# Delta rule: matrices held by their two diagonal blocks of 64 and multiplied block by block

### Which function is being tuned?

```python
def chunk_gated_delta_rule(q, k, v, g, beta):
    ...
    gc = jnp.cumsum(g.reshape(B, NC, C, H).transpose(0, 3, 1, 2), axis=-1)
    ...
    decay = jnp.exp(jnp.where(lower_incl, gc[..., :, None] - gc[..., None, :], -jnp.inf))
    a_mat = jnp.where(strict_lower, jnp.einsum("bhncd,bhnsd->bhncs", k_beta, kc) * decay, 0.0)
    lhs = a_mat + jnp.eye(C, dtype=a_mat.dtype)
    rhs = jnp.concatenate([v_beta, k_beta * jnp.exp(gc)[..., None]], axis=-1)
    sol = lax.linalg.triangular_solve(lhs, rhs, left_side=True, lower=True, unit_diagonal=True)
    u, w = sol[..., :DV], sol[..., DV:]
    qk = jnp.einsum("bhncd,bhnsd->bhncs", qc, kc) * decay
    ...
```

### What does the change do?

The blocks on the diagonal are kept side by side: a head takes 64 columns instead of 128, with one block on partitions 0 to 63 and the other on 64 to 127; four heads take 256 columns. The tables `strict`, `lev`, `lev0t` are stored so, and `ident2` and `cum2` added; the third layer's table is 384 columns smaller. Every VectorE, ScalarE and GpSimd operation on these matrices has 256 columns. `four` is replaced by `blocks`, eight 64 x 64 x 64 matmuls, in `dn_first` and `dn_second`; `dn_apply` writes its second product into two banks, one for each block, and copies it by two ScalarE instructions. `dn_at` turns by matmuls with the identity in place of transposes. `dn_aq` uses one bank for four heads.

```diff
-def fourth(s, tt):
-    return bc(s[:, 4 * tt:4 * tt + 4].unsqueeze(2), [P, 4, P])
+def fourth(s, tt, n=P):
+    return bc(s[:, 4 * tt:4 * tt + 4].unsqueeze(2), [P, 4, n])
+
+def heads_of(t):
+    return bc(t.unsqueeze(1), [P, 4, 64])
...
+BLOCKS = (slice(0, 64), slice(64, 128))
...
-    c.ring = [[c.Er[:, 0, :], c.Er[:, 1, :]], [c.ST, c.SKVf]]
+    c.ring = [[t[:, 0:SEQ] for t in pair] for pair in ((c.Er[:, 0, :], c.Er[:, 1, :]), (c.ST, c.SKVf))]
...
     def dn_first(c, n, tt, r):
...
-        s.activation(c.Ar[:, tt, :], K.bank[4 + r % 4], ACT.Copy).then_inc(c.S["tx"], 1)
+        s.activation(c.Ar[:, tt, :], K.bank[4 + r % 4][:, 0:SEQ], ACT.Copy).then_inc(c.S["tx"], 1)
...
     def dn_apply(c, tt, rs):
-        W.wait_ge(S["rot"], rs[1] + 1)
+        W.wait_ge(S["rot"], rs[2] + 1)
         W.wait_ge(S["rot"], at["first", 4, tt] + 1)
-        s.activation(c.Er[:, tt, :], K.bank[4 + rs[1] % 4], ACT.Copy).then_inc(c.S["ap_a"], 1)
+        for x in range(2):
+            t = s.activation(h4(c.Er[:, tt, :])[:, :, 64 * x:64 * x + 64], h4(K.bank[4 + rs[1 + x] % 4][:, 0:SEQ]), ACT.Copy)
+        t.then_inc(c.S["ap_a"], 1)
...
     def dn_at(c, tt, r):
-        q, idb = h4(c.T[:, tt, :]), bc(K.ident.unsqueeze(1), [P, 4, P])
-        W.wait_ge(c.S["aq"], 8)
+        q, idb = h4(c.T[:, tt, :]), heads_of(c.tab["ident2"])
+        W.wait_ge(c.S["aq"], 4)
         W.wait_ge(c.S["at"], tt + 1)
-        v.tensor_tensor(q, h4(c.Ar[:, tt, :]), bc(c.tab["lev0t"].unsqueeze(1), [P, 4, P]), ALU.mult).then_inc(S["v_own"], 1)
+        v.tensor_tensor(q, h4(c.Ar[:, tt, :]), heads_of(c.tab["lev0t"]), ALU.mult).then_inc(S["v_own"], 1)
...
-            v.tensor_tensor(T, T, K.bank[4 + rs[0] % 4], ALU.subtract).then_inc(c.S["T"], 1)
+            v.tensor_tensor(T, T, K.bank[4 + rs[0] % 4][:, 0:SEQ], ALU.subtract).then_inc(c.S["T"], 1)
...
+    def blocks(o, left, right):
+        for h in range(4):
+            q = slice(64 * h, 64 * h + 64)
+            for row in BLOCKS:
+                t = pe.matmul(o[row, q], left[row, q], right[row, q], start=True, stop=True, skip_group_check=True)
+        return t
...
     def dn_kq(c, tt, rs):
...
         for h in range(4):
-            t = pe.matmul(o[:, h * P:h * P + P], c.ARG[:, tt, h * P:h * P + P], c.tab["cum"], start=True, stop=True, skip_group_check=True)
+            for x, row in enumerate(BLOCKS):
+                t = pe.matmul(o[row, 64 * h:64 * h + 64], c.ARG[row, tt, 64 * h:64 * h + 64], c.tab["cum"][row, row], start=True, stop=True, skip_group_check=True)
...
-    def dn_aq(c, tt, rs):
+    def dn_aq(c, tt, r):
         W.wait_ge(c.S["kq"], 2 * tt + 2)
-        for hp in range(2):
-            b, o = rot(rs[hp])
-            for h in range(2):
-                kq = c.KQ[:, tt, 2 * hp + h, :]
-                t = pe.matmul(o[:, h * SEQ:h * SEQ + SEQ], kq[:, 0:P], kq, start=True, stop=True, skip_group_check=True)
...
+        b, o = rot(r)
+        for h in range(4):
+            kq = c.KQ[:, tt, h, :].rearrange("p (w n) -> p w n", w=2)
+            for row in BLOCKS:
+                t = pe.matmul(o[row, h * P:h * P + P], kq[:, 0, row], kq[:, :, row], start=True, stop=True, skip_group_check=True)
+        t.then_inc(S["rot"], 1)
...
     def dn_at(c, tt, r):
-        W.wait_ge(c.S["aq"], 4 * tt + 3)
+        W.wait_ge(c.S["aq"], 2 * tt + 1)
         b, o = rot(r)
-        turn4(o, c.Ar[:, tt, :]).then_inc(S["rot"], 1)
+        for h in range(4):
+            for row in BLOCKS:
+                t = pe.matmul(o[row, 64 * h:64 * h + 64], c.Ar[row, tt, 64 * h:64 * h + 64], K.ident[row, row], start=True, stop=True, skip_group_check=True)
+        t.then_inc(S["rot"], 1)
...
-        four(o, c.ring[n % 2][tt], c.T[:, tt, :]).then_inc(S["rot"], 1)
+        blocks(o, c.ring[n % 2][tt], c.T[:, tt, :]).then_inc(S["rot"], 1)
...
-            four(o, TT, X).then_inc(S["rot"], 1)
+            blocks(o, TT, X).then_inc(S["rot"], 1)
...
-        four(o, X, TT).then_inc(S["rot"], 1)
+        blocks(o, X, TT).then_inc(S["rot"], 1)
...
     def dn_apply(c, tt, rs):
...
-        four(o, c.TT[:, tt, :], c.R2[:, tt, 1024:1536]).then_inc(S["rot"], 1)
+        for h in range(4):
+            for row in BLOCKS:
+                t = pe.matmul(o[row, h * P:h * P + P], c.TT[row, tt, 64 * h:64 * h + 64], c.R2[row, tt, 1024 + h * P:1152 + h * P], start=True, stop=True,
+                              skip_group_check=True)
+        t.then_inc(S["rot"], 1)
...
-        b, o = rot(rs[1])
-        four(o, c.KBE[:, tt, :], c.TT[:, tt, :]).then_inc(S["rot"], 1)
...
+        (b0, o0), (b1, o1) = rot(rs[1]), rot(rs[2])
+        for h in range(4):
+            for row, o in zip(BLOCKS, (o0, o1)):
+                t = pe.matmul(o[:, 64 * h:64 * h + 64], c.KBE[row, tt, h * P:h * P + P], c.TT[row, tt, 64 * h:64 * h + 64], start=True, stop=True, skip_group_check=True)
+        t.then_inc(S["rot"], 2)
```

More of the change, by code:

```diff
@@ L153, in tables @@
     c.add("sel", 256)
-    c.add("strict", 128)
-    c.add("lev", 768)
-    c.add("lev0t", 128)
+    for name in ("ident2", "cum2", "strict", "lev0t"):
+        c.add(name, 64)
+    c.add("lev", 384)
     return {"keep": keep, "a": a, "b": b, "c": c}
@@ L194, in constants, with own @@
         lev.append((i[None, :] // (2 * b) == i[:, None] // (2 * b)) & (i[None, :] % (2 * b) >= b) & (i[:, None] % (2 * b) < b))
+    def own(m):
+        return np.concatenate([m[0:64, 0:64], m[64:P, 64:P]], 0).astype(f)
     x = np.arange(384)
@@ L210, in constants @@
         "sel": np.concatenate([np.repeat((i[:, None] // 64 == c), P, 1) for c in range(2)], 1).astype(f),
-        "strict": (same & (i[:, None] > i[None, :])).astype(f),
-        "lev": np.concatenate(lev, 1).astype(f), "lev0t": lev[0].T.astype(f),
+        "ident2": own(np.eye(P)), "cum2": own(same & (i[:, None] <= i[None, :])), "strict": own(same & (i[:, None] > i[None, :])),
+        "lev": np.concatenate([own(m) for m in lev], 1), "lev0t": own(lev[0].T),
         "onehot": np.ascontiguousarray(onehot),
@@ L704, in solve @@
             for tt in range(2):
-                self.add("dn_aq", c, tt, [self.rot(("aq", tt, w)) for w in range(2)])
+                self.add("dn_aq", c, tt, self.rot(("aq", tt)))
                 yield
@@ L731, in solve @@
                 if n == 5:
-                    self.add("dn_apply", c, 0, [self.rot(("apply", 0, w)) for w in range(2)])
-            self.add("dn_apply", c, 1, [self.rot(("apply", 1, w)) for w in range(2)])
+                    self.add("dn_apply", c, 0, [self.rot(("apply", 0, w)) for w in range(3)])
+            self.add("dn_apply", c, 1, [self.rot(("apply", 1, w)) for w in range(3)])
             yield
@@ L980, in third_views @@
     c.KBE = by2(ar.take(1024))
-    c.Ar, c.AT = by2(ar.take(1024)), by2(ar.take(1024))
+    AT = ar.take(1024)
+    c.Ar, c.AT = by2(ar.take(512)), by2(AT[:, 0:512])
     c.Er = by2(ar.take(1024))
-    c.QKT = ar.take(1024)
+    c.QKT = ar.take(512)
     c.ST = ar.take(512)
@@ L992, in third_views @@
     c.KQ = KQ.rearrange("p (t h n) -> p t h n", t=2, h=4)
-    c.T, c.TT = by2(KQ[:, 0:1024]), by2(KQ[:, 1024:2048])
-    c.ARG, c.DM, c.DT = [by2(c.R1[:, 1024 * i:1024 * i + 1024]) for i in range(3)]
+    c.T, c.TT = by2(KQ[:, 0:512]), by2(KQ[:, 1024:1536])
+    c.ARG, c.DM, c.DT = [by2(c.R1[:, 1024 * i:1024 * i + 512]) for i in range(3)]
     c.QKTv = by2(c.QKT)
-    c.O = c.T
+    c.O = by2(KQ[:, 0:1024])
     c.B = c.GA[:, 0:2048].rearrange("p (h n) -> p h n", h=8)
-    c.Aout, c.qT = c.Z, c.AT.rearrange("p t n -> p (t n)").rearrange("p (c t) -> p c t", c=4)
+    c.Aout, c.qT = c.Z, AT.rearrange("p (c t) -> p c t", c=4)
     c.lines = c.GA[:, 0:3072].rearrange("p (h n) -> p h n", h=8)
@@ L1533, in dn_spread @@
         for tt in range(2):
-            s.activation(h4(c.ARG[:, tt, :]), fourth(c.gg, tt), ACT.Copy).then_inc(c.S["spread"], 1)
+            s.activation(h4(c.ARG[:, tt, :]), fourth(c.gg, tt, 64), ACT.Copy).then_inc(c.S["spread"], 1)
     def dn_kq(c, tt, rs):
@@ L1545, in dn_at @@
         W.wait_ge(S["rot"], r + 1)
-        s.activation(c.AT[:, tt, :], K.bank[4 + r % 4], ACT.Copy).then_inc(c.S["at"], 1)
+        s.activation(c.AT[:, tt, :], K.bank[4 + r % 4][:, 0:SEQ], ACT.Copy).then_inc(c.S["at"], 1)
     def dn_first(c, n, tt, r):
@@ L1912, in dn_kq @@
         W.wait_ge(c.S["sv"], 17)
-        v.tensor_tensor(h4(g), fourth(c.gcum, tt), h4(K.bank[4 + rs[2] % 4]), ALU.subtract).then_inc(c.S["sub"], 1)
+        v.tensor_tensor(h4(g), fourth(c.gcum, tt, 64), h4(K.bank[4 + rs[2] % 4][:, 0:SEQ]), ALU.subtract).then_inc(c.S["sub"], 1)
         W.wait_ge(c.S["sub"], tt + 1)
@@ L1964, in dn_second @@
             W.wait_ge(c.S["tt_p"], 2)
-        v.tensor_tensor(TT, TT, K.bank[4 + rs[-1] % 4], ALU.subtract).then_inc(c.S["TT"], 1)
+        v.tensor_tensor(TT, TT, K.bank[4 + rs[-1] % 4][:, 0:SEQ], ALU.subtract).then_inc(c.S["TT"], 1)
     def dn_scale(c, tt):
@@ L2510, in layout @@
                   dtb=rows(a["dn_dt_bias_2"]), sink=rows(a["swa_sinks_2"]), relb=relb,
```

(2 more changed lines are left out.)

42 lines of the change are left out of this document (19 added, 23 removed).

### What does the profiler show before the change?

One profiled execution on the slowest core, in us unless ns is written; L12 is line 12 of the kernel. 1 busy time (PEld: TensorE's weight loads), 2 busy tenths in 40 slices (PEclk: granted clock), 3 DMA queues, 4 the chain that ended last, 5 costly groups with the idle time before them and its releaser, 6 DMA issues.

```text
span 1274.3 us, 17607 instructions
## 1 busy us (share of the span) xinstructions
PE 1228.6 (96%) x6856; PEld 1024.5 (80%) x6856; DVE 861.0 (68%) x1476; ACT 707.1 (55%) x1167; POOL 199.3 (16%) x234
## 2 busy tenths in 40 slices
PE   6899999999999999999898999999989999999998
PEld 5688778776888888877687888888878877888887
DVE  4577737763697878776467777877787466765554
ACT  6445545554676556666475565666762243755442
POOL 2064505550000000161110000011036000000000
PEclk9899999999999999999998999999999999999999
DMA  7553334431265555542227455463331225465551
GB/s 259 213 188 129 132 133 165 144 121 67 99 231 199 184 184 195 175 161 104 100 100 274 145 193 198 167 227 133 103 129 67 86 80 198 144 218 181 187 196 66
DMA packets 28289, 199.93 MB, mean 157 GB/s; under 512 B 3168, under 2 KB 3184, under 8 KB 4912
## 3 DMA queue, kind: packets, MB, share of 16 engines
q1 hardware_dynamic: 27216, 194.03, 43.7%
q0 software_dynamic: 848, 4.49, 1.0%
q10 hardware_dynamic: 144, 0.30, 0.1%
HBM read 196.19 MB, written 2.62 MB: 156 GB/s over the span
## 4 chain that ended last, share of the span: by engine, by line
PE 82%; DVE 9%; ACT 3%; POOL 2%; issue 2%; DMA 1%; POOLq 0%; SPq 0%; DVEq 0%; ACTq 0%
PE ps L2083 23%; PE ps L2116 20%; PE ps L2241 16%; PE ps L2245 8%; DVE wl L1599 3%; PE ps L2326 2%; PE ps L2101 2%; POOL small L1175 2%; PE ps L2149 1%; PE ps L2169 1%; PE ps L2136 1%; PE ps L2184 1%; PE ps L2194 1%; ACT wh L1330 1%; PE ps L2159 1%
## 5 line engine op out<-in xcount | busy, mean ns | idle before, releaser
L1599 DVE TENSOR_TENSOR wl<-raw,wh 128x1024 fp32r<-128x1024 f32 (+1 forms) x366 | 440.5, 1230 | 44.4 <-ACT wh L1330 44.3
L1330 ACT ACTIVATE wh<-raw 128x1024 fp32r<-128x1024 f32 (+1 forms) x366 | 372.9, 1049 | 115.1 <-PE ps L2083 70.6
L2083 PE MATMUL ps<-wh,XX 128*128 128x512 f32 (+1 forms) x1056 | 284.8, 402 | 1.5 <-ACT XX L1346 0.8
L2241 PE MATMUL ps<-XX,wh 128*128 128x512 f32 x960 | 239.9, 392 | 0.0
L2083 PEld LDWEIGHTS ps<-wh,XX 128*128 128x128 f32 x1056 | 189.0, 190 | 39.7 <-issue 4.1
L1175 POOL TENSOR_TENSOR small<-small,keep 128x16 f32<-128x16 f32 (+2 forms) x36 | 84.5, 2348 | 803.4 <-DVE small L1612 467.0
L2241 PEld LDWEIGHTS ps<-XX,wh 128*128 128x128 f32 x960 | 174.1, 189 | 32.2
L2083 PE MATMUL ps<-wl,XX 128*128 128x512 f32 (+1 forms) x528 | 142.3, 391 | 7.3 <-DVE wl L1599 7.2
L2245 PEld LDWEIGHTS ps<-XX,wl 128*128 128x128 f32 x960 | 130.8, 190 | 11.3 <-DVE wl L1599 2.1
L2245 PE MATMUL ps<-XX,wl 128*128 128x256 f32 x960 | 134.1, 282 | 1.2 <-DVE wl L1599 1.2
L2116 PE MATMUL ps<-wh,HH 128*128 128x512 f32 x392 | 125.2, 401 | 5.6 <-ACT arena L1451 4.1
(11 more groups left out here) (227 smaller groups left out, 1345.1 us busy)
## 6 DMA issues: line engine op xcount, KB each, us to landing
raw<-in_w SPq DMA_DIRECT2D x181, 1024.0 KB, 5.0
scr<-arena POOLq DMA_DIRECT2D x1, 1536.0 KB, 5.7
raw<-in_w SPq DMA_DIRECT2D x2, 528.0 KB, 4.1
x<-in_xr SPq DMA_DIRECT2D x2, 512.0 KB, 6.4
x<-in_x SPq DMA_DIRECT2D x2, 512.0 KB, 7.5
arena<-scr POOLq DMA_DIRECT2D x1, 1024.0 KB, 6.4
out<-x SPq DMA_DIRECT2D x2, 512.0 KB, 2.6
arena<-in_c POOLq DMA_DIRECT2D x1, 908.0 KB, 5.1
```

Source lines behind the costliest of these rows:

```text
L1330: s.activation(K.wh[n % RING][:, o], K.raw[n % RAW][:, o], ACT.Copy).then_inc(S["hi"], 1)
L1599: v.tensor_tensor(K.wl[n % RING][:, o], K.raw[n % RAW][:, o], K.wh[n % RING][:, o].bitcast(F32), ALU.subtract).then_inc(S["lo"], 1)
L2083: e = pe.matmul(o, xa[:, 4 * si + j, t], wt[:, j, :], start=i == 0 and si == 0, stop=i == 11 and si == 1, skip_group_check=True)
L2241: e = pe.matmul(K.bank[b], h[:, k, cols], K.XX[:, k], start=k == 0, stop=False, skip_group_check=True)
```

### What were the times without the change?

| | |
|---|---|
| median of 3 runs | 1276.23 us (1276.17 to 1276.35) |
| profiled execution | 1276.27 us |
| its span | 1274.3 us |
| TensorE busy | 1228.6 us, 96% |
| VectorE, ScalarE, GpSimd busy | 68%, 55%, 16% |
| granted TensorE clock, mean | 0.992 |

### What happened to the run time?

The kernel now needs 0.67% less time.

The changed kernel took **1267.8 us** (median of 4 executions, 1266.8 to 1269.0) beside 1276.2 us for the kernel before (4 executions, 1275.6 to 1276.4): a ratio of **0.9933, interval 0.992 to 0.9947**, which is faster by 0.5 to 0.8%. The forecast was 1268.3 us in a range of 1265.5 to 1273.0. The execution that was profiled is the slowest of the four: 1268.95 us, span 1267.0, so the two traces lie 7.32 us apart where the medians lie 8.4.

A forecast was written before the change was run, and what follows sets the result against it. TensorE, busy 96% of the span, was taken as the bound. Gains of 6.3, 1.0, 1.0, 0.1 and 1.0 less 0.8 and 0.6 sum to 8.0 us: from 1276.27 to 1268.3 us, range 1265.5 to 1273.0.

The forecast's parts named there:

- Steps 1 and 2: `dn_first` and `dn_second`: seven stretches of 24 records gain 0.90 us each, 6.3 us; two of 16 gain 1.0 us.
- Step 3: The two `dn_first` of n = 1: both waits for VectorE go, leaving `warm` pure cost; gain 1.0 us.
- Step 4: `dn_kq`'s cumulative sums: 8 records go from 0.78 to 0.71 us, twice; gain 0.1 us.
- Steps 5 to 7: `dn_aq` gains 1.0 us; `dn_at`, by products with the identity, loses 0.8 us; `dn_apply`, with more shape changes, loses 0.6 us.
- Step 8: Beside TensorE: halved copies and products on other engines, fewer table columns loaded, scan instructions kept; gain nothing.
- The rule against it: `blocks`: a skill's rule that different row tiles cannot access one PSUM bank at once; if it held, 1285.8 us.
- the rival of turns: `blocks`: the two row halves take turns at one bank, 9.5 us lost, 1285.8 us; chance 0.10 in full.
- The late copies: Between `dn_first` of tt 1 and its `dn_second`: ScalarE copies late, stalls of 2 us, 1270.3 us; chance 0.12.
- The clock: Half the array at work lowers the granted clock for one stretch, losing 1.7 us, 1270.0 us; chance 0.03.

The follow-up runs named there:

- e3: The changed kernel without the eight constant matmuls (`warm`) ahead of `dn_first` of n = 1: 1263.7 us, ratio 0.9904.
- e2: The kernel before, keeping 512 columns, with only the products of `dn_first`, `dn_second` and `dn_apply` cut to diagonal quarters: 1269.3 us, ratio 0.9944.
- e9: The changed kernel with the products of `blocks` in the order upper, upper, lower, lower, twice: 1268.0 us, ratio 0.994.
- e4: The changed kernel with `blocks` making four full 128 x 128 x 128 products in place of eight quarter products: 1276.1 us, ratio 0.9998.
- e1: The changed kernel with `blocks` issuing the four products of the upper row half, then the four of the lower: 1273.4 us, ratio 0.9978.
- e6: The changed kernel without `warm` in `dn_first`, with five constant matmuls in `dn_kq` and `dn_apply` of tile 0 behind the last `dn_second`: 1267.0 us, ratio 0.9921.

### Why was the prediction right?

**Steps 1 and 2**, the bulk, came out as worked: 0.94 us a stretch for 0.90, and 6.60 + 0.55 for 6.3 + 0.5. The price of a wave of quarters, read from L2149 at the other end of the kernel, held (0.058 us). The small surplus is in the rounding of that step to 0.06: 22 steps of it are 0.04 us a stretch. The changes of shape, put at 0.25 us, came out at that within 0.02.

**Step 3**: both waits went, and +1.64 stands against +1.5. The row that carried this step, VectorE's operations at half their size, came out at 0.83 to 0.99 us for the 0.9 foreseen. That `warm` was "now pure cost" is shown by e3; e2 shows the waits that return without the small operands.

**Step 4** lies beside the clock's fall in the changed kernel's profile, but e9 runs the same instructions up to `dn_first`, and its granted clock was 1.00 there: from the second transposes of `dn_kq` to `dn_aq` it takes 5.85 us (940.78 to 946.63) for the 5.94 of before (941.62 to 947.56), +0.09 for +0.1. The changed kernel's profile took 7.39, so the fall cost it 1.54. **Steps 5 to 7** came out within 0.2 us: +0.99 for +1.0, -0.64 for -0.8, -0.55 for -0.6. For `dn_apply` of tt 0 the 2.75 us worked out met 2.67 (992.96 to 995.63). **Step 8** held: the shorter copies and products gave nothing beyond step 3's waits, as far as e4's time can show, and the scan took the same time to 0.01 us.

That the total came so close is in part luck. The rows of the table and step 4 add up to 8.7 us, 0.7 above the sum; the clock's fall, which the sum did not have, took 1.5 back in the profiled execution.

**The rule against it.** Pairs start 0.007 us apart in one bank, in different partitions: the rival of turns, whose sign was the other one, is refuted by the trace, and with it, for quarters on the diagonal, the sentence of the Trainium skill, "TensorEngine Tiling (Array Packing)", Gotcha 1: PSUM Pressure, that different row tiles cannot access the same PSUM bank at once. The count by bank and quadrant of partitions of "PSUM — Partial Sum Buffer", PSUM bank collisions raise a hardware error, also in the Trainium skill, agrees with the trace; the sentence on row tiles that this section quotes as well does not. e1 shows that the loss the rival feared exists in part, but by the order of issue, not by the bank: with the halves issued apart two thirds of the gain go.

**The late copies** did not come; ScalarE waited 23.8 us. **The clock** fell for one stretch that cost 1.5 us, close to the rival's 1.7, but not by its mechanism: the granted clock was 1.00 in all stretches of quarters. What the prediction did not have is that one idle, the same in both kernels, is followed by a fall in some executions and not in others. Each of the eleven profiles has a fall at one of two places: at 942 us in the changed kernel, e4 and e6, near 885 in before and the other seven. The changed kernel, e1, e3, e4 and e9 run the same instructions up to `dn_first`, and they fall on both sides. So it belongs to the scatter of a run, 2.1 us here between fastest and slowest, and not to the change.

What stays open: why the clock's fall lies where it does in a given execution, which no run here settles, and with it what a constant filler gives in the mean.

### What carries over to other kernels?

Work that is zero off the diagonal of a product is worth cutting out where TensorE is the bound: take the price of a quarter from wherever the kernel already runs one, add one price for every change of shape, and issue the quarters in turn, because TensorE looks only a few records ahead for one that fits the free half. After an engine's operands shrink, look again at every filler that was sized for the old wait. And before filling a wait, ask what it is a wait for: constants that need the same bank go behind it.

### What did the runs show of the hardware?

- Matmuls of different quarters start out of program order. With eight records of one half ahead (e1), the other half's first started beside the fifth, at 970.69 us; with four (e9), beside the first. In both, three records that stood earlier in the program had not started. The distance is known from this one shape alone.
- One change of shape fewer, from the half-array products of L2450 (64*128) to the quarters of L2338 (64*64), saved 0.14 us (2.67 against 2.53 us). Quarters with 64 and then 128 moving columns followed each other at no price that the trace shows: e6's 16 records of L2338 lead to L2441 after 0.52 us (991.19 to 991.71), the first step of 0.10 and seven of 0.06.
- A granted clock of 0.50 behind an idle TensorE cost 1.30 us in six projection matmuls (2.93 for 1.63) and 1.68 us in five constants (4.11 for 2.43). The fall near 885 us, where TensorE was waiting anyway, cost next to nothing: before had it and the changed kernel had not, and they were 0.17 us apart ahead of it (L2194 at 882.50, L2205 at 882.33) and at 941 us (941.62 and 941.45).
